# Sample's value row on VectorE, padded queries, three idle products, and sums interleaved in a hybrid decoder step

## The edit

- The staging buffers of the last weight halves are dealt out anew (`RAW_OF`; of the last ten halves three, not two, use buffers 2 and 3).
- The LAST tile is dropped from the `vb` products. Sample's value row is made from a second copy of the `vb` weights in ordinary layout (`w_vb`, 8 blocks of 256 KB, loaded by GpSimd's queue into two buffers): VectorE multiplies each block by sample's x as a scalar per partition and accumulates, and one product with all ones sums the partitions and spreads the row. ACT's and GpSimd's work on the late rows of `vb` goes too.
- The GLA queries are stored padded with zeros to 128 rows for each head, so the products with keys and state use all 128 rows instead of 64.
- Three idle products follow the first x tile's products.
- Sample's 8 column sums at the end are no longer made in one block but one at a time between the products of `down(b)` and `down(c)`.
- ACT splits the cached values in pieces of 3, 3 and 2 pages after heads 3, 4 and 5, later in each head than before (it was 4 and 4); VectorE's gates of heads 3 and more come after the pieces; the GLA norm moves from head 5 to head 6. Several semaphores are merged.

```diff
+RAW_OF = [0, 1] * 6 + [2, 3, 0, 1, 2, 0, 1, 0, 1, 0]
+
+
 def raw_of(i):
 
-    return 2 + i % 2 if i in (2 * U_X0 + 4, 2 * U_X0 + 5) else i % 2
+    return RAW_OF[i]
...
-GLA_NORM = 5
+GLA_NORM = 6
-HELD = [MINE, LAST]
-    + [("vb0", t) for t in HELD] + [("vb1", t) for t in HELD] + [("v1", t) for t in TOKENS] + PANELS[:10] + [("qB", 0)]
+    + [("vb0", MINE), ("vb1", MINE)] + [("v1", t) for t in TOKENS] + PANELS[:10] + [("qB", 0)]
+IDLE_START, IDLE_MORE = 9, 3
...
-SL_AT, SPLIT_V = 32, [3, 4]
+SPLIT_V = {3: range(0, 3), 4: range(3, 6), 5: range(6, 8)}
...
-        eb, enb, qe, ke = (put(n, [P, 2, P]) for n in ("eb", "enb", "qe", "ke"))
+        eb, ke = (put(n, [P, 2, P]) for n in ("eb", "ke"))
+        qe = put("qe", [P, GH, P])
...
-                add_late(f"vb{i}", vbs[0:LROWS, 1, 2 * P * i:2 * P * i + 2 * P])
-
+
+
+            pool.wait_ge(sem("suffix_full"), 5)
+            for k in range(KT):
+                if k > 1:
+                    pool.wait_ge(sem("vb_summed"), k - 1)
+                pool.dma_start(vbw[:, k % 2, :], IN["w_vb"][k]).then_inc(sem(f"vbw_loaded{k % 2}"), 16)
...
+            def idle_work(times):
+                for n in range(times):
+                    last = mm(psum[:, 7, :], idle[:, 0:P], idle[:, :], start=True, stop=True)
+                last.then_inc(sem("idle_done"), 1)
...
                         first_keys()
+                        idle_work(IDLE_MORE)
                         continue
...
-                token_major(U_VB0 + i, f"vb{i}", HELD)
+                token_major(U_VB0 + i, f"vb{i}", [MINE])
...
+            pe.wait_ge(sem("turn_read"), READ["vb1", MINE])
...
-            pe.wait_ge(sem("late_added"), 5)
-            mm(psum[:, 5, :], ones[0:1, :], vbs[0:1, 1, :], start=True, stop=True).then_inc(sem("vB_full"), 1)
+            pe.wait_ge(sem("vb_summed"), KT)
+            mm(psum[:, 5, :], ones, vbs[:, 1, :], start=True, stop=True).then_inc(sem("vB_full"), 1)
...
-                last = mm(psum[:, 3 + h % 2, P * (h // 2):P * (h // 2) + P], ke[rows, h // 2, :], qe[rows, h // 2, :],
+                last = mm(psum[:, 3 + h % 2, P * (h // 2):P * (h // 2) + P], ke[:, h // 2, :], qe[:, h, :],
...
-                last = mm(out, st[rows, h // 2, :], qe[rows, h // 2, :], start=False, stop=True)
+                last = mm(out, st[:, h // 2, :], qe[:, h, :], start=False, stop=True)
...
             a, b, c, d = range(UT - PAIRED, UT)
             down(a)
-            down(b, (0,))
-            out = out_bank()
+            sample_out = out_bank()
+            sums = iter(range(KT))
+
+            def sample_sum():
+
+                for k in itertools.islice(sums, 1):
+                    ins = mm(sample_out[:, k:k + 1], acc[:, P * k:P * k + P], ones[:, 0:1], start=True, stop=True)
+                    if k == KT - 1:
+                        full(ins)
             pe.wait_ge(sem("summed"), UT)
-            for k in range(KT):
-                last = mm(out[:, k:k + 1], acc[:, P * k:P * k + P], ones[:, 0:1], start=True, stop=True)
-            full(last)
-            down(b, (1,))
+            down(b, (0, 1), sample_sum)
+            down(c, (0,), sample_sum)
             out = out_bank()
             pe.wait_ge(sem("sample_rows"), 1)
             full(mm(out[:, 0:KT], ones, zs[:, :], start=True, stop=True))
-            down(c, (0,))
...
+                        act.wait_ge(sem("w_low"), 2 * U_VB0 + 1)
...
-                read_late(f"vb{i}", vbs[0:LROWS, 1, 2 * P * i:2 * P * i + 2 * P])
...
+                if h in SPLIT_V:
+
+                    act.wait_ge(sem("ss_ready"), 1)
+                    act.wait_ge(sem("vc_loaded"), 16 * NPAGE)
+                    for p in SPLIT_V[h]:
+                        do(vch[:, p, :], vc[:, p, :], ACT.Copy).then_inc(sem("vc_high"), 1)
...
+            def sample_values(c):
+
+                for n in range(2):
+                    k = 2 * c + n
+                    dve.wait_ge(sem(f"vbw_loaded{n}"), 16 * (c + 1))
+                    if k == 0:
+                        ins = ve.tensor_scalar(vbs[:, 1, :], vbw[:, n, :], xown[:, k, P:P + 1], None, ALU.mult)
+                    else:
+                        dve.wait_ge(sem("vb_summed"), k)
+                        ins = ve.scalar_tensor_tensor(out=vbs[:, 1, :], in0=vbw[:, n, :], scalar=xown[:, k, P:P + 1],
+                                                      in1=vbs[:, 1, :], op0=ALU.mult, op1=ALU.add)
+                    ins.then_inc(sem("vb_summed"), 1)
+            dve.wait_ge(sem("xown_set"), 16)
+            sample_values(0)
             for i in range(10, 18):
                 low(i)
+                if i in (11, 15):
+                    sample_values(1 + (i - 11) // 4)
 
             for i in range(2):
                 for n, b in enumerate(GX_BANKS):
@@ -1659,6 +1693,7 @@
                         .then_inc(sem("gx_low"), 1)
                 low(18 + 2 * i)
                 low(19 + 2 * i)
+            sample_values(3)
...
-            ve.tensor_tensor(qe[:, :, :], qbT[:, :, 0:P], eb[:, :, :], ALU.mult).then_inc(sem("qke_ready"), 2)
+            of = qe[:, :, :].rearrange("p (i e) n -> p i e n", e=2)
+            for e in range(2):
+
+                rows, others = (slice(GDK * x, GDK * x + GDK) for x in (e, 1 - e))
+                step(ve.memset(of[others, :, e, :], 0.0))
+                ve.tensor_tensor(of[rows, :, e, :], qbT[rows, :, 0:P], eb[rows, :, :], ALU.mult)\
+                    .then_inc(sem("qke_ready"), 1)
...
-                if h < SCORED[-1] + 4:
+                if h <= SCORED[-1] + 1:
                     gates(GATES_IN[h])
...
                 for x in FOX_PIECES.get(h, []):
                     piece(x)
+                if SCORED[-1] + 1 < h < SCORED[-1] + 4:
+                    gates(GATES_IN[h])
```

More of the change, by code:

```diff
@@ L13 @@
+import itertools
 from contextlib import ExitStack
@@ L161 @@
 X_LAST_LOW = slice(KD_AGAIN_AT, P)
-IDLE_START = 9
+IDLE_START, IDLE_MORE = 9, 3
 EAGER = 4
@@ L177 @@
 AHEAD = 2
-SL_AT, SPLIT_V = 32, [3, 4]
+SL_AT = 32
+SPLIT_V = {3: range(0, 3), 4: range(3, 6), 5: range(6, 8)}
 XL_AT = 32
@@ L187 @@
 LATER_BANKS, GX_BANKS = [3, 4, 5, 3, 4], [3, 4, 5, 0]
+VT_CLEARED, ALR_FILLED, Q_FIRST_CLEARED, KD_CLEARED, QL_CLEARED = 2, 4, 8, 9, 11
 def used_up(u):
@@ L295, in build @@
         late_part = nc.alloc_sbuf_tensor_at("late_part", [LROWS, WIDE], F32, offset=SUMS)
+        vbw = nc.alloc_sbuf_tensor_at("vbw", [P, 2, GV], F32, offset=top[0] - size([P, 2, GV]))
         put = over(SUMS, top[0] - SUMS)
@@ L349, in build @@
         put = over(ALR, top[0] - ALR)
-        eb, enb, qe, ke = (put(n, [P, 2, P]) for n in ("eb", "enb", "qe", "ke"))
+        eb, ke = (put(n, [P, 2, P]) for n in ("eb", "ke"))
+        qe = put("qe", [P, GH, P])
+        enb = nc.alloc_sbuf_tensor_at("enb", [P, 2, P], F32, offset=ALR + 2 * size([P, 2, P]))
         consts = keep("consts", [P, 5, P])
@@ L508, in _ @@
                     .then_inc(sem("later_summed"), 1)
-            for i in range(2):
-                add_late(f"vb{i}", vbs[0:LROWS, 1, 2 * P * i:2 * P * i + 2 * P])
+            pool.wait_ge(sem("suffix_full"), 5)
[3 more added lines that the diff above has]
+                pool.dma_start(vbw[:, k % 2, :], IN["w_vb"][k]).then_inc(sem(f"vbw_loaded{k % 2}"), 16)
             pool.wait_ge(sem("k_read"), 3)
@@ L518, in _ @@
             add_late("v1", vt[0:LROWS, 1, LAST, :])
-            pool.wait_ge(sem("late_added"), 5)
+            pool.wait_ge(sem("late_added"), 3)
             vdst = OUT["v"].rearrange("n (i d) -> n i d", i=2)
@@ L545, in _ @@
             pool.wait_ge(sem("vc_loaded"), 16 * NPAGE)
[L546 to L549, removed]
+            for h in range(FH):
+                for p in SPLIT_V.get(h, []):
                     pool.wait_ge(sem("vc_high"), p + 1)
@@ L553, in _ @@
                     pool.wait_ge(sem("vc_low"), p + 1)
-                add_halves(SPLIT_V[n])
-            for h in range(SPLIT_V[-1] + 1, FH):
                 add_halves(h)
@@ L643, in _ @@
             pe.wait_ge(sem("idle_set"), 1)
-            for n in range(IDLE_START):
-                last = mm(psum[:, 7, :], idle[:, 0:P], idle[:, :], start=True, stop=True)
-            last.then_inc(sem("idle_done"), 1)
+            idle_work(IDLE_START)
             keys(U_K0, (0, 1), 0, True)
@@ L799, in _ @@
             for h in range(GH):
-                rows = slice(GDK * (h % 2), GDK * (h % 2) + GDK)
-                last = mm(psum[:, 3 + h % 2, P * (h // 2):P * (h // 2) + P], ke[rows, h // 2, :], qe[rows, h // 2, :],
+                last = mm(psum[:, 3 + h % 2, P * (h // 2):P * (h // 2) + P], ke[:, h // 2, :], qe[:, h, :],
                           start=True, stop=True)
@@ L812, in scores @@
                     pe.wait_ge(sem("ks_high"), 3 * h)
-                    pe.wait_ge(sem("ks_low"), h)
-                    pe.wait_ge(sem("ql_ready"), h)
-                    pe.wait_ge(sem("ql_cleared"), 2)
+                    pe.wait_ge(sem("kq_low"), 2 * h)
```

(53 more changed lines are left out.)

## The program it belongs to

```python
qa, ka, va, fa, qb, kb, vb, rb, alr, ga, gb = split(x @ w_in)
# GLA, prompt, in blocks of 128 tokens
o = scores @ vc + (qc * exp(bc)) @ state
state = exp(b_last) * state + k_dec.T @ vc
# GLA, sample (one token)
s = exp(g) * s + k[:, None] * v[None, :]
o = q @ s
# FFN
hdn = silu(x @ w_gate) * (x @ w_up)
y = layer_norm(ALPHA * x + hdn @ w_down)
```

## Where the time went without the edit

| | |
|---|---|
| time, median of 3 runs | 431.42 us (431.0 to 433.24) |
| the profiled execution's own time | 431.29 us |
| span of its slowest core (the page and all rows are of this core) | 429.5 us |
| TensorE (PE) busy | 417.6 us, 97% |
| VectorE (DVE) busy | 231.5 us, 54% |
| ScalarE (ACT) busy | 173.8 us, 40% |
| GpSimd (POOL) busy | 64.9 us, 15% |
| share of PE in the chain that ended last | 92% |

### One profiled run, no edit

How to read it: one execution, slowest core, us unless ns; L and a number is a source line. 1 busy time by engine, 2 the same in 40 slices (tenths; PEclk the granted TensorE clock), 3 DMA queues, 4 the chain that set the end, 5 groups by cost and what they waited for, 6 DMA issues and landing times.

```text
span 429.5 us, 8016 instructions; the slowest of 8 cores (426.0 to 429.5 us)
## 1 busy us (share of the span) xinstructions
PE 417.6 (97%) x3268; PEld 393.4 (92%) x3268; DVE 231.5 (54%) x364; ACT 173.8 (40%) x341; POOL 64.9 (15%) x69
## 2 busy tenths in 40 slices
PE   6999999999999999999999999999999999999994
PEld 3999999998999999988999887899999999999993
DVE  3655002892443550022678997673678655666555
ACT  3635117553344531116654776210473323322240
POOL 0001320034000023342850480000000000000000
PEclk9899999999999999999999999999999999999998
DMA  8896000203322548399999443349939999999501
GB/s 202 268 273 171 13 3 3 74 26 99 98 99 98 169 124 228 108 322 328 342 324 296 148 147 100 100 132 298 339 116 274 306 348 344 329 300 344 206 2 49
DMA packets 25030, 81.05 MB, mean 189 GB/s; under 512 B 3880, under 2 KB 5569, under 8 KB 24866
## 3 DMA queue, kind: packets, MB, share of 16 engines
q1 hardware_dynamic: 23122, 75.45, 55.5%
q0 software_dynamic: 1872, 5.10, 3.7%
HBM read 79.13 MB, written 1.40 MB: 188 GB/s over the span
## 4 chain that ended last, share of the span: by engine, by line
PE 92%; ACT 4%; DMA 2%; issue 1%; DVE 1%; SPq 0%; DVEq 0%
PE psum L784 32%; PE psum L615 10%; PE psum L638 6%; PE psum L640 6%; PE psum L639 6%; PE psum L1070 3%; PE psum L1072 2%; PE psum L1071 2%; PE psum L873 2%; PE psum L990 2%; DMA xs<-xT 2%; PE psum L995 2%; PE psum L735 2%; PE psum L734 2%; PE psum L736 2%; PE psum L820 1%
## 5 line engine op out<-in xcount | busy, mean ns | idle before, releaser
L638 PE MATMUL psum<-wh,xh 128*128 128x256 f32 (+1 forms) x208 | 59.5, 286 | 0.0
L639 PE MATMUL psum<-wl,xh 128*128 128x256 f32 (+1 forms) x208 | 59.1, 284 | 0.0
L640 PE MATMUL psum<-wh,xl 128*128 128x256 f32 (+1 forms) x208 | 59.0, 284 | 0.0
L784 PEld LDWEIGHTS psum<-x,far 128*128 128x128 f32 x464 | 53.1, 191 | 0.5
L784 PE MATMUL psum<-x,far 128*128 128x129 f32 x464 | 53.4, 274 | 0.0
L1530 DVE TENSOR_TENSOR wl<-raw,wh 128x1024 fp32r<-128x1024 f32 (+1 forms) x20 | 24.4, 1232 | 28.2 <-ACT wh L1127 28.0
L638 PEld LDWEIGHTS psum<-wh,xh 128*128 128x128 f32 x208 | 39.2, 189 | 0.1
L639 PEld LDWEIGHTS psum<-wl,xh 128*128 128x128 f32 x208 | 39.2, 189 | 0.0
L640 PEld LDWEIGHTS psum<-wh,xl 128*128 128x128 f32 x208 | 39.2, 189 | 0.0
L784 PE MATMUL psum<-xown,far 128*128 128x129 f32 x288 | 35.4, 277 | 0.5 <-ACT mrow L1142 0.4
L784 PEld LDWEIGHTS psum<-xown,far 128*128 128x128 f32 x288 | 33.4, 191 | 1.7 <-ACT mrow L1142 0.7
(11 more groups left out here) (379 smaller groups left out, 901.3 us busy)
## 6 DMA issues: line engine op xcount, KB each, us to landing
far<-w_ffn SPq DMA_DIRECT2D x33, 512.0 KB, 14.6
raw<-w_all SPq DMA_DIRECT2D x19, 512.0 KB, 4.7
far<-w_own SPq DMA_DIRECT2D x18, 512.0 KB, 18.4
far<-w_down SPq DMA_DIRECT2D x17, 512.0 KB, 15.8
near<-w_ffn SPq DMA_DIRECT2D x11, 512.0 KB, 10.8
near<-w_own SPq DMA_DIRECT2D x8, 512.0 KB, 16.9
xs<-xT SPq DMA_DIRECT2D x7, 522.0 KB, 5.3
far<-w_merge SPq DMA_DIRECT2D x6, 512.0 KB, 13.5
```

The lines of the kernel that those rows point to most:

```text
L638: mm(out, xh[:, k, cols_of(t)], high[:, k, :], start=(k == 0), stop=False)
L639: mm(out, xh[:, k, cols_of(t)], low[:, k, :], start=False, stop=False)
L640: last = mm(out, xl[:, k, cols_of(t)], high[:, k, :], start=False, stop=(k == KT - 1))
L784: ins = mm(out, w[:, k, :], x[:, k, :], start=(k == 0), stop=(k == w.shape[1] - 1))
```

## Forecast, written ahead of the run

The prediction took TensorE to bound the kernel (busy 97% of the span, 92% of the chain). Gains of 2.6 + 1.3 + 0.7 + 0.2 = 4.8 us gave 426.6 us, range 424.4 to 429.3 us.

## Timing with the edit

Run time went down by 1.6%.

The kernel after takes 425.54 us (median of 4 runs, 423.82 to 426.03) against 431.86 us for the kernel before (431.00 to 433.24): a ratio of 0.9844, 95% interval 0.9809 to 0.9878. The forecast was 426.6 us. Most of the gain did come from the place that was named for it, but the terms of the sum were off in both directions.

The account below looks back on a forecast made before the run.

Parts of the forecast that it names:

- The late tiles: In the `vb` products: dropping two late tiles saves 3.8 us, less 1.2 us of waiting; net gain 2.6 us.
- The wait: First tile of v1: TensorE waits about 1.2 us, as the last weight half comes 1.5 us earlier, not 3.8.
- The move of the last half: Last weight half ahead of v1: the new buffers bring its high part 1.5 us earlier.
- The padded queries: GLA's products: no changes between 64 and 128 rows gain 1.5 us, less 0.2 us in score products; net 1.3 us.
- ScalarE's shorter bursts: Attention: the moved bursts give 0.2 us at most.
- The three idle products: Kernel start: about 2.4 us stay empty; even odds that the clock holds, worth 0.7 us.
- The price of one fall: Kernel start: the clock at 0.51 and 0.64 between 12 and 16 us cost 1.5 us.
- The sums at the end: Kernel end: more overlap and perhaps a held clock cancel `down(b)`'s wait for `summed` and sample's row falling due: 0 us.
- The way to the other side: Past products: extra 2 MB and VectorE's multiply-adds delay six weight halves about 1 us each, giving 432.5 us; no own chance.

## Review

### Why the prediction was right, and where it was wrong

The time, 425.54 us, lies inside the range of 424.4 to 429.3 us, and the gain of 6.3 us is above the forecast of 4.8 us. The main cause of the outcome: two late tiles (the 18 rows with the sample token) of 16 products each were dropped from the `vb` steps together with a new dealing of the staging buffers, and the stretch from the first `vb` to the first `own` product fell from 40.78 to 37.13 us.

**The late tiles, forecast 2.6 us, measured 3.65 us: the price of the products right, the wait mis-sized.** The prediction took 3.8 us for the products and gave 1.2 us back as a wait for the last weight halves in the first tile of v1. The price of the products holds: with them put back the stretch took 40.48 us and TensorE never waited. The wait was mis-sized. The shortest stretch of any core of the kernel after is 36.73 us and the mean 37.13 us, so 0.4 us of it is wait and what follows from it; kernels with the same code there had up to 1.2 us on the mean of their cores. The few waits stand ahead of the second `vb` step (0.24 and 0.46 us on two cores) and in v1 (0.36 us on one). The kernel before had 0.3 us of the kind itself, which the prediction did not count: 3.75 + 0.3 - 0.4 is 3.65 us. The prediction also said that the weights set the pace there. In the kernel before they hardly did, as four cores never waited for them; they do so once the late products are gone and the buffers are dealt as before: with the old dealing put back alone TensorE waited 2.1 to 3.4 us on every core, and the kernel took 40.17 us in this stretch and 429.04 us in all. The move of the last half was read well, 1.5 us earlier in the prediction and 1.7 us on the mean of the cores (from 12.5 to 10.8 us behind the first `vb` product). But the new dealing moved the first weight half of the second `vb` step by more, 3.65 us (from 4.15 to 0.50 us behind), and ahead of that step TensorE's longest wait stood on six of eight cores with the old dealing.

**The padded queries, forecast 1.3 us, measured 1.78 us: right mechanism, size off.** GLA's 16 output products fell from 0.21 to 0.12 us each, 1.44 us in all. The score products, now of full height, gave 0.15 us back. The rest, 0.48 us, was not in the sum: the product that spreads sample's value row had one row and has 128 now, and it, the row of products ahead of it and the one behind it became 0.2, 0.1 and 0.2 us shorter. By the Trainium skill, TensorEngine Tiling (Array Packing), Key Properties, a change of the tiling mode drains TensorE. The trace agrees with that: at a granted clock of 1.00 the same products take 0.21 us each where heights of 64 and 128 rows alternate and 0.12 us where they don't. No run undid the padding alone, so its share is read from these rows.

**ScalarE's shorter bursts, forecast at most 0.2 us, measured 1.99 us: this step failed.** The prediction gave 0.2 us at most to the moved and shorter pieces in which ScalarE splits the cached values, and no reason for it; the profile before names only 0.46 and 0.44 us of wait there. It missed that a short wait on TensorE costs more than its length, 0.7 us each here, and that a third head had two, too short to be listed (0.12 and 0.08 us), which cost it 0.65 us. With ScalarE's old order alone put back, the three heads took 8.30, 8.52 and 8.63 us again instead of 7.57, 7.80 and 7.97 us.

**The three idle products, forecast 0.7 us at even odds, measured none.** The clock fell near the start on 3 of 8 cores both before and after. The price of one fall was set at 1.5 us; the clocks of 0.51 and 0.64 over 2 us each make it 1.7 us, and every fall near the start cost that but one: on the slowest core of the kernel after the clock stayed down twice as long, for 3.4 us of loss, and its first `vb` product started at 142.3 us. Without them the `vb` part starts at 139.18 us, with them at 139.04 us, inside the scatter of the DMA arrivals.

**The sums at the end, forecast 0 us, measured +0.97 us on the mean core: this step failed as well.** The prediction let a better overlap and a steadier clock pay for the waits. There is no overlap: a pair of sum products costs 0.22 us alone or between others. The waits, 0.7 us for the last of VectorE's sums and 0.3 and 0.4 us ahead of the sample's rows, add 1.3 us on every core. The steadier clock pays only where it would have fallen: with the sums in one block again five cores took 7.9 us from the last FFN panel to the last `down` product and three took 9.5 us, against 9.3 us on every core with the spread sums. Those three were also the slowest cores of that run, so the time hardly moves (424.68 against 425.54 us), which is why this miss didn't show.

**The way to the other side, 432.5 us through delayed halves of the past products, didn't come.** From the start of the past products to the first `vb` product every core took 20.76 us before and after; VectorE's eight multiply-adds and the extra 2 MB fit in.

So the total was right partly by luck, as misses of opposite sign met: 1.8 and 1.5 us too little for the bursts and the other two gains, and about 1.7 us too much at the two ends of the kernel. From 4.8 us they lead to the 6.5 us of the stretches.

### What to carry to other kernels

When work is taken off the busiest engine, look for the chain that runs beside it at nearly the same length: here each of the two was worth 0.3 to 0.6 us alone and 3.65 us together, so an ablation of one part must not be read as the value of the other. Put an engine's long, patient work behind its short copies that free a buffer for the bound engine. Small products spread between large ones are not free, and their new place brings the waits of all that depends on them closer.

### What the runs showed of the hardware that was not expected

- A wait of 0.46 us that the profile names on TensorE lengthened its stretch by 0.72 us. The profile counts from the end of the product ahead, but without the wait the next one starts before that end: in the kernel before, core 2, the starts around the wait lie 0.73 us apart, 0.11 us in the kernel after, and the 16 products behind it then take 1.78 us from first to last start, not 1.68. In the third head two waits of 0.12 and 0.08 us go with starts 0.40 and 0.34 us apart in place of 0.11, and the head is 0.65 us longer (8.62 against 7.97 us).
- A product of one row cost 0.2 us itself against the same product with 128 rows, and the rows of products around it 0.3 us together; 0.1 us of that stands ahead of the score products, which had 64 rows, and may be theirs.
- The clock can halve in a stretch in which TensorE is busy throughout: on core 2 of the kernel with the old dealing it was 0.76 from 412 to 414 us and 0.50 from 414 to 416 us, with 2.00 of 2.00 us busy in both, after a wait of 0.69 us at 410.6 us and products of one column between those of 512.
